# An mLSTM block on eight cores: all input slots loaded and turned first, with gates, queries and modulation interleaved behind them, and five smaller moves

## The chip, the cores and the metric

One Trainium2 chip, all 8 cores; each core runs the same program and computes 128 of the 1024 tokens. The metric is the device time in microseconds (us) of the slowest core, the median of several executions. TensorE is called PE below, VectorE DVE, ScalarE ACT, GpSimd POOL; SP is the engine that issues nearly all DMAs, in one queue.

## The reference

One residual block on x (1024 tokens x 1024 features, fp32), with a modulation vector from c:

```python
mod = silu(c) @ ada_w + ada_b                       # six rows of 1024: sh1, sc1, g1, sh2, sc2, g2
h = rms_norm(x) * (1.0 + sc1) + sh1
proj = h @ w_in                                     # q, k (4 heads x 128), v, o (1024 each), 8 gates
# mLSTM: per head num = sum_s p[t,s] v[s], p = exp(decay) * (q . k), den = sum_s p[t,s]
hc = rms_norm(num / max(|den|, exp(-m))) * norm_w * sigmoid(o)
x = x + g1 * (hc @ w_out)
h = rms_norm(x) * (1.0 + sc2) + sh2
x = x + g2 * ((silu(h @ w_gate) * (h @ w_up)) @ w_down)     # d_ff 2816
out = rms_norm(x) * final_norm_w
```

## The kernel before

A core sees its tokens as 9 **slots** of 128 token rows (`x[s]`, 512 KB each), covering the whole context its own 128 tokens can attend to. The program is written by hand for each engine; every engine runs its list in order and waits on semaphores.

1. **Front.** For each slot ACT sums squares (`square`), DVE scales the slot by the reciprocal root (`xn`), PE turns it (`turn_slot`, L911) and DVE and ACT copy the turned halves out of PSUM into `xT` (`keep_xT`; `DVE_BOTH` names the slots of which DVE copies both halves). sh1 and sc1 come from eight 1 MB pieces `ada0[k]`: PE multiplies piece k by silu(c) (`mod_rows`, L920), DVE copies the rows (`keep_rows`), PE turns them into two columns (`mod_columns`, L930), DVE adds the bias (`mod_cols`), and ACT modulates feature tile k of `xT` (L476, one instruction for all 9 slots). It can begin only when all nine slots are turned, since it covers all of them.
2. **Gates and queries.** `gates(k)` (L942, L944) and `queries(k)` (L956) add feature tile k to the gate rows and to q. Pieces `WQ`, `WQ+1` of the weight `stream` (1 MB each) hold the query weights.
3. q is scaled by DVE (L693), PE makes U = K-weights x q (`u_tile`, L994, 8 tiles, pieces `WK`) and the **output gate** (`output_gate`, L1003, 8 feature tiles k, pieces `WO`, 2 matmuls a tile). Meanwhile ACT and DVE make the decay rows from the gates: tanh, exp, ln, then scans (L699 to L728, 14 steps). PE turns those rows (`row_columns`, L1014 to L1020) behind output-gate tile `ROWS_AFTER`.
4. Scores (L1031) against each slot, DVE multiplies by the decay (`weighted`), PE forms the weighted sums over xn (L1054, 8 feature tiles d) and, behind d = 0, the row sums of p (L1049, 9 matmuls with a matrix of ones). DVE combines (`f_sum`), PE applies the values (L1075).
5. In between DVE adds up the other four modulation rows (`add_rests`, from 24 pieces `rest` and 4 pieces `gate`); PE turns two of them into columns (`mod2_columns`, L1101) and spreads two (`gate_row`, L1096).
6. **Feed-forward.** 33 pieces of 1 MB from `FF` on; ACT casts each to a high part (`split_high`, L447), DVE subtracts for the low part (`low`, L614), PE multiplies in three passes (L900). `up(g, half)` and `down(g)` for 11 groups g.
7. **End.** Norm over the row: two ACT squares, a DVE add, ACT root, DVE reciprocal, two DVE products (L892), two output DMAs.

A matmul of the source in plain fp32 is two matmul instructions in the trace (L1003: 16 in the source, 32 in the trace); the fp32r ones of L900 are one. SP issues its DMAs in the order written, each behind its own semaphore wait: slots and `ada0` in turn, then the stream. A feed-forward piece may land only where something has been read: the first five go where `xn` lies and wait for the last weighted sum.

## Time and profile before

| | us |
|---|---|
| median of 3 runs | 304.13 (301.48 to 328.59) |
| the profiled execution | 303.16 |
| its span, slowest core (core 2) | 301.5 |
| spans of the eight cores | 295.7 to 301.5 |
| PE busy | 269.3 (89% of the span) |
| DVE busy, ACT busy | 195.6, 140.2 |
| moved by DMA | 83.82 MB, mean 278 GB/s |

The page cuts the span into 40 equal slices of 7.54 us and gives, for each, the busy share of the engines in tenths, the granted clock of TensorE and the rate of the DMAs. The chain of waits follows the work that ended last back to its start. A wait is named by what ended it.

### The profile page before, as it was taken

How to read it: one execution, taken by the hardware profiler on the slowest of the kernel's cores; microseconds unless marked ns; L12 is line 12 of the kernel's file. 1: busy time of each engine (PE TensorE's matmuls, PEld its weight loads, DVE VectorE, ACT ScalarE, POOL GpSimd, SP SyncE). 2: the span in 40 equal slices, each digit the busy share in tenths (PEclk: the TensorE clock that was granted, in tenths of full speed). 3: DMA queues.
4: the chain of work that ended last, by engine and by line, in shares of the span. 5: the costliest groups of instructions: out<-in, count | busy, mean ns of one | idle time of the engine just before them, and what ended most of it. 6: DMA issues, size and time to landing. Idle time of an engine off the chain costs nothing.

```text
span 301.5 us, 3692 instructions; the slowest of 8 cores (295.7 to 301.5 us)
## 1 busy us (share of the span) xinstructions
PE 269.3 (89%) x1400; PEld 215.7 (72%) x1400; DVE 195.6 (65%) x249; ACT 140.2 (46%) x182; POOL 18.8 (6%) x41
## 2 busy tenths in 40 slices
PE   0565859998999999999999999999999999999980
PEld 0542635688665888888888878877888888888860
DVE  0464543008928387899788345763988888888945
ACT  5414243955215000196000445366668876666642
POOL 8110000020016000001000000000000000000000
PEclk9998775699998999999999999969999999999997
DMA  7999999999963999999955999999999999970001
GB/s 181 307 330 330 348 342 339 337 338 317 322 234 63 286 307 328 348 353 333 342 184 186 284 315 349 335 312 344 345 339 340 349 340 328 301 315 0 0 0 70
DMA packets 15233, 83.82 MB, mean 278 GB/s; under 512 B 2380, under 2 KB 2540, under 8 KB 7408
## 3 DMA queue, kind: packets, MB, share of 16 engines
q1 hardware_dynamic: 14112, 81.95, 81.1%
q0 software_dynamic: 960, 1.63, 2.6%
q8 instruction: 11, 0.18, 0.2%
q14 instruction: 6, 0.05, 0.1%
q10 hardware_dynamic: 144, 0.01, 0.0%
HBM read 83.04 MB, written 0.52 MB: 277 GB/s over the span
## 4 chain that ended last, share of the span: by engine, by line
PE 81%; DMA 10%; SPq 4%; DVE 2%; ACT 1%; issue 1%; DVEq 0%; ACTq 0%
PE B L900 35%; PE B L1031 10%; PE B L1054 10%; DMA xn<-x 10%; PE B L1003 5%; PE B L1075 5%; PE B L956 3%; PE B L994 3%; SPq L352 2%; PE B L942 1%; SPq L335 1%; PE B L1049 1%; PE B L920 1%; PE B L1101 1%; PE B L1096 1%; PE B L930 1%
## 5 line engine op out<-in xcount | busy, mean ns | idle before, releaser
L614 DVE TENSOR_TENSOR low<-raw,high 128x2048 fp32r<-128x2048 f32 x37 | 83.6, 2288 | 20.5 <-ACT high L447 20.5
L447 ACT CAST high<-raw 128x2048 fp32r<-128x2048 f32 x37 | 69.4, 1911 | 58.3 <-PE B L1031 30.1
L900 PE MATMUL B<-high,h2H 128*128 128x512 f32 x88 | 36.8, 418 | 0.9 <-DVE h2L L853 0.9
L900 PE MATMUL B<-high,h2L 128*128 128x512 f32 x88 | 35.4, 402 | 0.0
L900 PE MATMUL B<-low,h2H 128*128 128x512 f32 x88 | 35.3, 401 | 0.0
L911 PE MATMUL B<-ident,xn 128*128 128x128 f32 x72 | 14.0, 361 | 20.1 <-DVE xn L669 17.5
L1054 PE MATMUL B<-PT,xn 128*128 128x256 f32 x144 | 31.4, 379 | 0.0
L1031 PE MATMUL B<-U,xT 128*128 128x256 f32 (+1 forms) x144 | 31.2, 379 | 0.0
L1031 PEld LDWEIGHTS B<-U,xT 128*128 128x128 f32 x144 | 27.4, 190 | 4.1 <-issue 0.5
L1054 PEld LDWEIGHTS B<-PT,xn 128*128 128x128 f32 x144 | 27.4, 190 | 3.7
L642 DVE SCALAR_TENSOR_TENSOR acc<-rest,cact,acc 128x1024 f32<-128x1024 f32 x22 | 28.2, 1283 | 1.9
L911 PEld LDWEIGHTS B<-ident,xn 128*128 128x128 f32 x72 | 11.4, 187 | 24.4 <-DVE xn L669 13.1
L453 ACT ACTIVATE junk<-xn 128x1024 f32<-128x1024 f32 x9 | 9.5, 1057 | 25.1 <-DMA xn<-x 25.1
L900 PEld LDWEIGHTS B<-high,h2H 128*128 128x128 f32 x88 | 17.2, 195 | 4.8 <-issue 1.5
L900 PEld LDWEIGHTS B<-low,h2H 128*128 128x128 f32 x88 | 17.3, 196 | 3.6 <-issue 0.2
L900 PEld LDWEIGHTS B<-high,h2L 128*128 128x128 f32 x88 | 17.1, 194 | 3.7
L900 PE MATMUL B<-high,aTH 128*128 128x512 f32 x44 | 17.2, 391 | 1.0 <-DVE aTL L875 1.0
L900 PE MATMUL B<-high,aTL 128*128 128x512 f32 x44 | 17.1, 389 | 0.0
L900 PE MATMUL B<-low,aTH 128*128 128x512 f32 x44 | 17.1, 389 | 0.0
L1003 PE MATMUL B<-raw,xT 128*128 128x512 f32 x32 | 15.9, 654 | 0.0
L579 ACT CAST aTH<-B 128x256 fp32r<-128x256 f32 x11 | 4.1, 372 | 24.2 <-PE B L1157 24.2
L1075 PE MATMUL B<-raw,F 128*128 128x256 f32 x64 | 14.2, 381 | 0.0
(169 smaller groups left out, 361.0 us busy)
## 6 DMA issues: line engine op xcount, KB each, us to landing
raw<-stream SPq DMA_DIRECT2D x49, 1024.0 KB, 16.8
rest<-ada_rest SPq DMA_DIRECT2D x24, 512.0 KB, 14.2
ada<-ada_first SPq DMA_DIRECT2D x8, 1024.0 KB, 21.2
xn<-x SPq DMA_DIRECT2D x9, 512.0 KB, 17.1
gate<-ada_gates SPq DMA_DIRECT2D x4, 1024.0 KB, 11.1
nwb<-norm_w POOLq DMA_DIRECT2D x1, 512.0 KB, 7.6
x_own<-x POOLq DMA_DIRECT2D x2, 256.0 KB, 9.5
fwb<-final_w POOLq DMA_DIRECT2D x1, 512.0 KB, 11.8
```

Of the source, the lines that this page charges most:

```text
L447: nc.scalar.copy(highs[i][:], raws[i][:]).then_inc(w_H, 1)
L453: nc.scalar.activation(junk[:], xn[:, s, :], ACT.Square, accum_out=ms[:, s:s + 1]).then_inc(ms_ok, 1)
L614: nc.vector.tensor_tensor(lows[i][:], raws[i][:], highs[i][:].bitcast(F32), ALU.subtract).then_inc(w_L, 1)
L642: nc.vector.scalar_tensor_tensor(acc[m][:], row, cact[:, r:r + 1], acc[m][:], ALU.mult, ALU.add).then_inc(ar_ok, 1)
L900: ins = nc.tensor.matmul(out_ap, lhs[a], rhs[b], start=first and i == 0, stop=last and i == 2, skip_group_check=True)
L911: ins = nc.tensor.transpose(B[(2 * s + j) % 4][:, k * P:(k + 1) * P], xn[:, s, d * P:(d + 1) * P], ident[:])
L956: ins = nc.tensor.matmul(B[6][:, h * P:(h + 1) * P], w[:, k % 4, h, :], own(xT, k), start=k == 0 and h == 0, stop=k == KD - 1, skip_group_ ...
L994: ins = nc.tensor.matmul(as_heads(B[U_BANK[d % 2]][:])[:, :, h, :], w[:, h, d % 4 * P:(d % 4 + 1) * P], qT[:, h, :].rearrange("p (a b) -> ...
L1003: ins = nc.tensor.matmul(B[GATE_BANK[j]][:], own(xT, k), w[:, k % 2, j * HALF:(j + 1) * HALF], start=k == 0, stop=k == KD - 1, skip_group_ ...
L1031: ins = nc.tensor.matmul(score(n), xT[:, k, cols_of(s)], U[:, k, query_cols(s, mixed)], start=k == 0 and SCORE_AT[n][1] == 0, stop=k == KD ...
L1054: ins = nc.tensor.matmul(B[SUM_BANK[d]][:, query_cols(s, mixed)], xn[:, s, d * P:(d + 1) * P], PT[:, p_cols(s)], start=n == 0, stop=n == N ...
L1075: return nc.tensor.matmul(B[HEAD_BANK[h]][:, 0:DV], lhs, w[:, k, :], start=k == 0, stop=k == KD - 1, skip_group_check=True)
```

## The change

- **DMA order (SP).** All nine slots first, then `ada0[0]`, the gate weights, `ada0[1]` to `[3]`, `WQ`, `ada0[4]` to `[7]`, `WQ+1`; before, slots and `ada0` pieces alternated and both query pieces came last.
- **PE and DVE in front.** All slots are turned, then `mod_rows(k)`, `mod_columns(k)`, `gates` and `queries` are interleaved by two tables. Slot 7's first half is copied by ACT.
- **ROWS_AFTER** 4 becomes 2: the rows of the gates are turned behind the third tile of the output gate.
- **Row sums.** DVE adds each slot's weights into a tile `PS` (9 adds of 128 x 256 and a memset); one matmul of 128 x 512 with ones replaces nine of 128 x 256.
- **Second modulation.** `mod2_columns(0)` moves ahead of the weighted sums, and its bias add with it; the two `gate_row(3, j)` move from behind `up(0, 1)` to around `mod2_columns(1)`.
- **First feed-forward piece.** ACT's `split_high(FF)` moves from ahead of the head norms to behind `og_high(3)`; DVE's `low(FF)` moves to the place of `low(FF + 1)`, and `low(FF + 2)` to behind `h2_low`.
- **Norms.** The DVE add of the two partial sums goes; ACT makes a bias column from the first (`mb`) between its squares. At the end DVE multiplies one half by `fwb` beside ACT's second square, and ACT scales it; the halves are sent second half first.

```diff
-DVE_BOTH = (1, 3, 5, 7)
-ROWS_AFTER = 4
+DVE_BOTH = (1, 3, 5)
+ROWS_AFTER = 2
+GATES_WITH = {2: (0,), 3: (1, 2), 4: (3,), 5: (4,), 6: (5,), 7: (6,)}
+Q_WITH = {3: (0, 1), 4: (2,), 5: (3,), 7: (4,)}
...
-MOD2_BANK = (2, 7)
+MOD2_BANK = (5, 7)
...
-G2_BANK = (5, 4)
+G2_BANK = (5, 6)
...
                 sp.dma_start(xn[:, s, :], x[s]).then_inc(x_in[s], 16)
-                if s == 2:
-                    sp.dma_start(wg_raw[:], w_gates).then_inc(wg_in, 16)
-                if s >= 1:
-                    first(s - 1)
-            load(WQ)
+            first(0)
+            sp.dma_start(wg_raw[:], w_gates).then_inc(wg_in, 16)
+            for k in range(1, KD):
+                first(k)
+                if k == 3:
+                    load(WQ)
             load(WQ + 1)
...
-            split_high(FF)
-
             nc.scalar.activation(sd[:, 11:12], eps[:, 0:1], ACT.Sqrt)
...
             og_high(3)
+            split_high(FF)
             split_high(FF + 1)
...
+                if j == 0:
+                    act.wait_ge(n2_ms, 1)
+                    nc.scalar.activation(mb[:, 0:1], ms[:, 10:11], ACT.Identity, bias=eps[:, 0:1], scale=1.0 / D).then_inc(n2_sum, 1)
...
-            nc.scalar.activation(sd[:, 9:10], ms[:, 9:10], ACT.Sqrt, bias=eps[:, 0:1], scale=1.0 / D).then_inc(n2_sd, 1)
+            nc.scalar.activation(sd[:, 9:10], ms[:, 11:12], ACT.Sqrt, bias=mb[:, 0:1], scale=1.0 / D).then_inc(n2_sd, 1)
...
+            act.wait_ge(e_rs, 1)
+            act.wait_ge(e_xf, 1)
+            nc.scalar.activation(xf[:], xf[:], ACT.Copy, scale=rstd[:, 10:11]).then_inc(e_out_act, 1)
...
+            def sum_slots(n):
+                s = ORDER[n]
+                dve.wait_ge(ps_ok, n + 1)
+                dve.wait_ge(p_ok, n + 1)
+                nc.vector.tensor_tensor(PS[:, query_cols(s, mixed)], PS[:, query_cols(s, mixed)], PT[:, p_cols(s)],
+                                        ALU.add).then_inc(ps_ok, 1)
...
-            low(FF)
             dve.wait_ge(den_mm, 1)
...
+            low(FF)
             low(FF + 1)
-            low(FF + 2)
...
-            mod_columns(KD - 2)
-            mod_rows(KD - 1)
-            mod_columns(KD - 1)
-            for k in range(KD):
-                gates(k)
-                if k < KD // 2:
-                    queries(k)
-            for k in range(KD // 2, KD):
-                queries(k)
+            pe.wait_ge(c_act, 1)
+            mod_rows(0)
+            mod_rows(1)
+            pe.wait_ge(small_ok, 1)
+            mod_columns(0)
+            mod_columns(1)
+            for k in range(2, KD):
+                mod_rows(k)
+                gates(GATES_WITH[k][0])
+                mod_columns(k)
+                for g in GATES_WITH[k][1:]:
+                    gates(g)
+                for q in Q_WITH.get(k, ()):
+                    queries(q)
+            gates(KD - 1)
+            for q in range(5, KD):
+                queries(q)
...
+            mod2_columns(0)
             for d in range(KD):
+                if SUM_BANK[d] == MOD2_BANK[0]:
+                    pe.wait_ge(md_ok, 1)
...
-                    for n in range(NSLOT):
-                        ins = weight_sum(n)
-                    ins.then_inc(rs_mm, 1)
+                    pe.wait_ge(ps_ok, NSLOT + 1)
+                    nc.tensor.matmul(B[ROWSUM_BANK][:], ones[:], PS[:], start=True, stop=True).then_inc(rs_mm, 1)
...
-            mod2_columns(0)
+            gate_row(3, 0, G2_BANK, g2_mm)
             mod2_columns(1)
+            gate_row(3, 1, G2_BANK, g2_mm)
...
             up(0, 1)
-            for j in range(2):
-                gate_row(3, j, G2_BANK, g2_mm)
```

The order on SP, the front of the program, before: slots (`xn`), gate weights, `ada` pieces, then the stream (the first two `raw` are `WQ` and `WQ+1`).

```order
L352 DMA xn<-x 128x1024
L335 DMA ada_5_61<-ada_first 128x2048
L352 DMA xn<-x 128x1024
L335 DMA ada_6_62<-ada_first 128x2048
L352 DMA xn<-x 128x1024
L335 DMA ada_7_63<-ada_first 128x2048
L332 DMA raw_149<-stream 128x2048
L332 DMA raw_150<-stream 128x2048
```

And in the change, the same place from the slots on:

```order
L357 DMA xn<-x 128x1024 x9
L340 DMA ada_0_56<-ada_first 128x2048
L359 DMA wg_raw<-w_gates 128x288
L340 DMA ada_1_57<-ada_first 128x2048
L340 DMA ada_2_58<-ada_first 128x2048
L340 DMA ada_3_59<-ada_first 128x2048
L337 DMA raw_152<-stream 128x2048
L340 DMA ada_4_60<-ada_first 128x2048
L340 DMA ada_5_61<-ada_first 128x2048
L340 DMA ada_6_62<-ada_first 128x2048
L340 DMA ada_7_63<-ada_first 128x2048
L337 DMA raw_153<-stream 128x2048
```

The last slot moves ahead of seven `ada` pieces, and the last `ada` piece moves behind one query piece.

PE in front, before, from the last slot on (`ident,xn` turns a slot, `ada,cact` is `mod_rows`, `sel,rows` is `mod_columns`, `xT,wgc` the gates, `xT,raw` the queries):

```order
L911 MATMUL B<-ident,xn 128x128 x8
L930 MATMUL B<-sel,rows_75 128x1 x2
L920 MATMUL B<-ada_6_62,cact 32x256 x8
L930 MATMUL B<-sel,rows_75 128x1 x2
L920 MATMUL B<-ada_7_63,cact 32x256 x8
L930 MATMUL B<-sel,rows_75 128x1 x2
L942 MATMUL B<-xT,wgc 32x288 x3
L942 MATMUL B<-xT,wgc 32x160
L944 MATMUL B<-xT,wgc 32x128
L956 MATMUL B<-xT,raw_149 128x128 x4
```

In the change, from the last `ada` piece on:

```order
L936 MATMUL B<-ada_7_63,cact 32x256 x8
L958 MATMUL B<-xT,wgc 32x288 x3
L958 MATMUL B<-xT,wgc 32x160
L960 MATMUL B<-xT,wgc 32x128
L946 MATMUL B<-sel,rows_75 128x1 x2
L972 MATMUL B<-xT,raw_153 128x128 x4
L958 MATMUL B<-xT,wgc 32x288 x3
L958 MATMUL B<-xT,wgc 32x160
L960 MATMUL B<-xT,wgc 32x128
L972 MATMUL B<-xT,raw_153 128x128 x12
```

Before, eight gate tiles and eight query tiles stand behind the last `ada` piece; now two gate tiles and four query tiles do.

PE around the first weighted sum (`PT,xn`), before, where the nine matmuls with ones stand behind it:

```order
L1054 MATMUL B<-PT,xn 128x256 x7
L1049 REGISTER_ALU
L1049 MATMUL B<-PT,ones 128x256
L1049 REGISTER_ALU
L1049 MATMUL B<-PT,ones 128x256
L1049 REGISTER_ALU
L1049 MATMUL B<-PT,ones 128x256 x7
```

And in the change:

```order
L1068 MATMUL B<-ones,acc_78 128x1 x8
L1074 REGISTER_ALU
L1074 MATMUL B<-PT,xn 128x256
L1074 REGISTER_ALU
L1074 MATMUL B<-PT,xn 128x256
L1074 REGISTER_ALU
L1074 MATMUL B<-PT,xn 128x256 x7
L1091 MATMUL B<-PS,ones 128x512
```

The nine are one now, and eight matmuls of one column (`mod2_columns(0)`) stand ahead of the sum.

## Rows read from the trace of the kernel before

**Rows 1.** Span and mean granted clock of the slowest and the fastest core.

```profile
core 2: 301.5 us, clock 0.937
...
core 4: 295.7 us, clock 0.964
```

**Rows 2.** The page's 40 slices of 7.54 us: granted clock, DMA rate.

```profile

...
GB/s 181 307 330 330 348 342 339 337 338 317 322 234 63 286 307 328 348 353 333 342 184 186 284 315 349 335 312 344 345 339 340 349 340 328 301 315 0 0 0 70
```

**Rows 3.** The chain of waits of core 2: start us, us, what, instructions.

```profile
13.37 29.17 DMA xn<-x
...
47.68 1.91 PE B L920 x16
...
65.32 3.78 PE B L956 x32
...
69.87 7.74 PE B L994 x64
77.61 8.59 PE B L1003 x20
...
88.74 7.04 PE B L1003 x12
...
130.75 3.88 PE B L1049 x18
...
190.56 3.46 PE B L1101 x32
...
196.24 8.29 PE B L900 x24
204.52 1.72 PE B L1096 x4
```

**Rows 4.** The same chain on core 4, the fastest.

```profile
64.05 7.74 PE B L994 x64
```

**Rows 5.** Timeline of core 2's front: start us, us, engine, line, out<-in, instructions.

```profile
36.58 0.51 PE L930 MATMUL B<-sel,rows 128*128 128x1 f32 x4
...
37.02 1.07 PE L920 MATMUL B<-ada,cact 128*32 128x256 f32 x16
...
50.72 10.02 ACT L476 ACTIVATE xT<-xT,mod 128x1152 f32<-128x1152 f32 x8 [3.91 <-DVE xT L662]
...
61.44 0.69 PE L942 MATMUL B<-xT,wgc 128*32 128x288 f32 x8
...
62.06 1.16 PE L956 MATMUL B<-xT,raw 128*128 128x128 f32 x8
```

**Rows 6.** Timeline, the decay rows: first ACT step and last DVE step.

```profile
65.38 0.50 ACT L483 ACTIVATE gates_tanh<-B,bcol 128x288 f32<-128x288 f32 x1 [3.35 <-PE B L944]
...
82.92 0.20 DVE L728 SCALAR_TENSOR_TENSOR thr_row<-cB,M 4x64 f32<-4x64 f32 x1
```

**Rows 7.** Stretches of 2 us on core 2: length, PE busy, clock, DMA share, GB/s.

```profile
56.00:58.00 2.00, 2.00 (x13) 0.50 1.00 340
...
90.00:92.00 2.00, 2.00 (x4) 0.50 0.00 0
```

**Rows 8.** Timeline of ACT and DVE where the feed-forward begins.

```profile
205.42 0.58 ACT L590 COPY g2b<-B 128x512 f32<-128x512 f32 x1 [0.47 <-PE B L1096]
...
206.76 1.91 ACT L447 CAST high<-raw 128x2048 fp32r<-128x2048 f32 x1
...
208.70 2.29 DVE L614 TENSOR_TENSOR low<-raw,high 128x2048 fp32r<-128x2048 f32 x1 [3.31 <-ACT high L447]
...
210.91 0.42 DVE L875 TENSOR_TENSOR aTL<-B,aTH 128x256 fp32r<-128x256 f32 x1
```

**Rows 9.** Timeline of the end.

```profile
296.86 0.16 DVE L885 TENSOR_TENSOR ms<-ms 128x1 f32<-128x1 f32 x1 [0.79 <-ACT junk L598]
...
298.36 1.01 SPq L373 DMA_DIRECT2D out<-x  x2
```

More of the change, by code:

```diff
@@ L159, in build @@
         fwb = at("fwb", [P, D], RW + 8192)
+        xf = at("xf", [P, HALF], RW)
         g2b = at("g2b", [P, D], RW + 12288)
@@ L599, in _ @@
                                      accum_out=ms[:, 10 + j:11 + j]).then_inc(e_ms, 1)
+                if j == 0:
+                    act.wait_ge(e_ms, 1)
+                    nc.scalar.activation(mb[:, 1:2], ms[:, 10:11], ACT.Identity, bias=eps[:, 0:1], scale=1.0 / D).then_inc(e_sum, 1)
+            act.wait_ge(e_ms, 2)
             act.wait_ge(e_sum, 1)
-            nc.scalar.activation(sd[:, 10:11], ms[:, 9:10], ACT.Sqrt, bias=eps[:, 0:1], scale=1.0 / D).then_inc(e_sd, 1)
+            nc.scalar.activation(sd[:, 10:11], ms[:, 11:12], ACT.Sqrt, bias=mb[:, 1:2], scale=1.0 / D).then_inc(e_sd, 1)
+            act.wait_ge(e_rs, 1)
+            act.wait_ge(e_xf, 1)
+            nc.scalar.activation(xf[:], xf[:], ACT.Copy, scale=rstd[:, 10:11]).then_inc(e_out_act, 1)
         @block.vector
@@ L669, in _ @@
                 nc.vector.tensor_scalar(xn[:, s, :], xn[:, s, :], rstd[:, s:s + 1], None, ALU.mult).then_inc(xn_ok, 1)
[L670 to L675 removed]
                 if s >= 1:
                     keep_xT(s - 1)
[L678 to L687 removed]
+            dve.wait_ge(b1_ok, 1)
+            keep_xT(NSLOT - 1)
+            keep_rows(0)
+            mod_cols(0)
+            dve.wait_ge(bif_in, 32 * NQUAD)
+            nc.vector.tensor_scalar(bcol15[:], bcol[:], 1.0 / CAP, None, ALU.mult).then_inc(small_ok, 1)
+            dve.wait_ge(b2_mm, 1)
+            nc.vector.tensor_scalar(b2[:, 0:KD], B[6][:, 0:KD], 1.0, None, ALU.add)
+            nc.vector.tensor_copy(b2[:, KD:2 * KD], B[6][:, KD:2 * KD]).then_inc(b1_ok, 1)
+            for k in range(1, KD):
                 keep_rows(k)
@@ L754, in _ @@
                 weighted(n)
-                add_rests(ROWS_WITH.get(n, 0))
+                if n < NSLOT - 1:
+                    add_rests(ROWS_WITH.get(n, 0))
+                sum_slots(n)
+            dve.wait_ge(b1_ok, 2)
+            dve.wait_ge(md_mm, 1)
+            nc.vector.tensor_tensor(mod2[:, 0:KD], B[MOD2_BANK[0]][:, 0:KD], b2[:, 0:KD], ALU.add).then_inc(md_ok, 1)
             add_rests(len(rest_left) - KD)
@@ L845, in _ @@
             dve.wait_ge(md_mm, 2)
-            dve.wait_ge(b1_ok, 2)
-            for m in range(2):
-                nc.vector.tensor_tensor(mod2[:, m * KD:(m + 1) * KD], B[MOD2_BANK[m]][:, 0:KD], b2[:, m * KD:(m + 1) * KD],
-                                        ALU.add).then_inc(md_ok, 1)
+            nc.vector.tensor_tensor(mod2[:, KD:2 * KD], B[MOD2_BANK[1]][:, 0:KD], b2[:, KD:2 * KD], ALU.add).then_inc(md_ok, 1)
             def h2_low(d):
@@ L860, in _ @@
             h2_low(KD - 1)
-            todo = list(range(FF + 3, NITEM))
+            todo = list(range(FF + 2, NITEM))
             def low_up_to(i):
@@ L883, in _ @@
                 nc.vector.tensor_tensor(x2[:, cols], x2[:, cols], x1[:, cols], ALU.add).then_inc(e_x, 1)
-            dve.wait_ge(e_ms, 2)
-            nc.vector.tensor_tensor(ms[:, 9:10], ms[:, 10:11], ms[:, 11:12], ALU.add).then_inc(e_sum, 1)
+            dve.wait_ge(fw_in, 16)
+            dve.wait_ge(e_x, 2)
+            nc.vector.tensor_tensor(xf[:], x2[:, HALF:D], fwb[:, HALF:D], ALU.mult).then_inc(e_xf, 1)
             dve.wait_ge(e_sd, 1)
@@ L888, in _ @@
             dve.wait_ge(e_rs, 1)
-            dve.wait_ge(fw_in, 16)
-            for j in range(2):
-                cols = slice(j * HALF, (j + 1) * HALF)
-                nc.vector.scalar_tensor_tensor(x2[:, cols], x2[:, cols], rstd[:, 10:11], fwb[:, cols], ALU.mult,
-                                               ALU.mult).then_inc(e_out, 1)
+            nc.vector.scalar_tensor_tensor(x2[:, 0:HALF], x2[:, 0:HALF], rstd[:, 10:11], fwb[:, 0:HALF], ALU.mult,
+                                           ALU.mult).then_inc(e_out, 1)
         @block.tensor
@@ L1045, in _, with mod2_columns @@
             pe.wait_ge(e_arg, NSLOT)
-            def weight_sum(n):
-                s = ORDER[n]
-                return nc.tensor.matmul(B[ROWSUM_BANK][:, query_cols(s, mixed)], ones[:], PT[:, p_cols(s)], start=n == 0,
-                                        stop=n == NSLOT - 1, skip_group_check=True)
+            def mod2_columns(m):
+                pe.wait_ge(ar_ok, (m + 1) * KD)
+                for d in range(KD):
+                    ins = nc.tensor.matmul(B[MOD2_BANK[m]][:, d:d + 1], acc[m][:, d * P:(d + 1) * P], ones[:, 0:1], start=True, stop=True)
+                ins.then_inc(md_mm, 1)
             def weighted_sum(n, d):
@@ L1097, in gate_row @@
                                  stop=True).then_inc(done, 1)
-            def mod2_columns(m):
-                for d in range(KD):
-                    ins = nc.tensor.matmul(B[MOD2_BANK[m]][:, d:d + 1], acc[m][:, d * P:(d + 1) * P], ones[:, 0:1], start=True, stop=True)
-                ins.then_inc(md_mm, 1)
             def og_turn(h):
@@ L1173, in _ @@
             up(0, 1)
-            for j in range(2):
-                gate_row(3, j, G2_BANK, g2_mm)
             for g in range(1, NG + 1):
```

44 lines of the change are left out of this document (13 added, 31 removed).

## Prediction

> **What bounds the kernel now.** I read the cores first. The slowest ends at 301.5 us and the fastest at 295.7 [rows 1]. Then the slices: the DMAs run at 330 to 348 GB/s from 15 us on, fall to 63 in the thirteenth slice, and carry nothing in the three slices from 271 to 294 us [rows 2]. So the last 1 MB pieces lie ready long before PE wants them, and transfers do not set the end. The granted clock is low in slices 4 to 8. Third, the chain of waits [rows 3, 4]. From U (L994) on it lies on PE nearly without a break, and it is the same length on every core: core 2 starts L994 at 69.87 and ends 231.6 later, core 4 starts it at 64.05 and ends 295.7 - 64.05 = 231.65 later. The whole 5.8 us between the two is made before L994. Anything that lets L994 start earlier on the slowest core moves the end by as much, as long as what PE consumes later still comes.
>
> In front the chain goes over the last slot, which lands at 13.37 + 29.17 = 42.54 us, because seven `ada0` pieces of 1 MB stand ahead of it in SP's queue [rows 3]. Only when it is turned can ACT modulate, 1.25 us a tile [rows 5]; only then come the gates and queries, the last four query tiles alone 3.78 us [rows 3], and PE runs part of this at half clock (0.50 at 56 to 58 us) [rows 7].
>
> **The front after the change, step by step.** When does a piece land? The slices give the bytes carried: 181, 307, 330, 330, 348 GB/s times 7.54 us are 11.28 MB at 37.7 us, and 342 GB/s to 42.54 us makes 12.95 MB [rows 2]. Ahead of and with the last slot stand 9 slots (4.72 MB), 7 `ada0` (7.34) and the gate weights (0.15), together 12.2. A piece thus lands when the bytes up to it plus 0.7 MB are through. I keep that rule and the same rates:
>
> - slots, 4.72 + 0.7 = 5.4 MB: 20.3 us. At an estimated 2 us of ACT and DVE work a slot, all is turned near 26.
> - `ada0[2]` 8.7 MB: 30.4. `ada0[3]`: 33.4. `WQ`: 36.3. `ada0[4]`: 39.4, then one every 3.1 us; `ada0[7]` 15.0 MB: 48.7. `WQ+1` 16.06 MB: 51.7.
>
> The first ends well before ACT may modulate tile 0 (28 to 29 us, behind `ada0[1]`), so from there the work goes with the pieces. For one piece PE needs 1.07 (L920) + 0.6 (gates) + 0.5 (L930) + 0.95 (a query tile, 3.78 / 4) = 3.1 us at full clock [rows 3, 5], as long as a piece takes to land. DVE's copy of the rows is behind the gate tile. The tail is: rows 48.7 to 49.8, gates(6) 50.4, columns 50.9, bias and modulation of tile 7 to 52.4; queries(4) waits for `WQ+1` and ends 52.7, gates(7) 53.3, three query tiles 56.15, and 0.77 for q's scaling (the last queries end at 69.10, L994 starts at 69.87) [rows 3]. **L994 starts at 56.9**, 13.0 earlier than on core 2 and 7.2 than on core 4 [rows 3, 4].
>
> That is with PE at full clock. Before, L994 starts between 64.05 [rows 4] and 69.87 [rows 3], by how long PE spent at 0.50; a stretch of L920 takes 1.91 us there for 1.07 [rows 3, 5]. Now two gate and four query tiles stand behind the last piece, where eight and eight stood, so I take a third of that spread for the slowest core, 2.0 us: **58.9**.
>
> The rate is what the trace shows, 340 GB/s [rows 2]. The Trainium skill ("DMA: Bandwidth & Descriptors", Specifications) gives about 358 GB/s as the HBM limit of one core; by it `WQ+1` would land at 49.7 instead of 51.7 and the front would end up to 2 us earlier. I use the row.
>
> **Behind L994.** The terms against the 231.6 us:
>
> 1. *Rows of the gates.* From the end of the gates to the last decay row 83.12 - 65.32 = 17.8 us pass [rows 3, 6]. That chain starts now at 53.3 and ends at 71.1. PE reaches `row_columns` at 56.9 + 7.74 + 3 x 1.72 (L1003: 8.59 / 20 x 4 a tile) = 69.8 [rows 3]. Before it came 3.1 us after the rows; now it waits **+1.3**. Behind it on PE are five output-gate tiles and all scores. Bounds: 0 if PE is slow in front, 2.
> 2. *mod2_columns(0)* stands on PE ahead of the weighted sums: half of 3.46 us [rows 3], **+1.73**. Before, it stood in a wait and cost nothing.
> 3. *Row sums.* 18 instructions of 3.88 go [rows 3]; two of L1096's shape come, 1.72 / 2 = 0.86 [rows 3]: **-3.02**. DVE's nine adds of 0.42 (as L875's 128 x 256 [rows 8]) lie in its waits for scores; the last is done before PE ends the first weighted sum, 3.9 us. Uncovered, each would cost 0.42.
> 4. *gate_row(3)* goes from ahead of `up(1, 0)`: -1.72. In its new place 0.86 + 1.73 + 0.86 = 3.45 fill the wait that 3.46 filled [rows 3], nothing. But ACT frees later: its two 0.58 copies still follow the first silu, so the cast for `down(0)` starts at 206.1 instead of 206.76, `low` follows to 210.3 and `aTL` to 210.75 [rows 8], where PE now arrives at 210.2. It waits 0.65: **-1.07**.
> 5. *Second norm*: a DVE add like L885 (0.16 [rows 9], and a handover) goes, **-0.2**. The late `split_high(FF)` costs nothing: ACT and DVE do as many pieces before x1 as before, and `low(FF + 2)` falls in DVE's idle 3 us ahead of the first silu.
> 6. *End*: the same add, and one product less ahead of SP; the second output issue starts about 298.5 instead of 299.0 [rows 9]: **-0.5**.
> 7. *Supply.* `rest` pieces 12 on wait for DVE's adds, which wait for `row_columns`. Before, the queue ran dry at 87 and stood at 0 at 90 to 92 [rows 7]. Now `row_columns` ends near 74, the adds begin near 77, and 28.0 MB issued by then keep the queue busy to 89: no gap. The value weights and `gate` pieces then land relative to PE as before, and the feed-forward pieces still wait for the last weighted sum. 0.
>
> The sum is +1.3 + 1.73 - 3.02 - 1.07 - 0.2 - 0.5 = -1.8. The span is 58.9 + 231.6 - 1.8 = 288.7. The profiled execution took 303.16 for a span of 301.5, 1.7 more: 290.4. That execution lies 1.0 below the median of 304.13 and between the two faster of the runs shown, so I predict 290.5.
>
> **Costs that no row shows.** After `row_columns` (2.5 us of small matmuls) the clock falls to 0.50 [rows 7], and 12 L1003 take 7.04 for 12 x 0.43 = 5.16 [rows 3]: 1.9 us. `mod2_columns(0)` is 1.7 us of one-column matmuls; the same fall behind it would cost 0 to 1.9. I take 0, as it is shorter. In the other direction, the first 24 feed-forward matmuls take 8.29 [rows 3], where 24 x 512 columns at 2.4 GHz are 5.1; the two `gate_row` in the wait may keep the clock up, 0 to -3. I take 0, since PE still waits there with small work.
>
> **The rivals.**
> - *PE goes through the front at half clock.* Each piece asks 6 us of PE against 3.1 of landing. From `ada0[7]` on alone: 48.7 + 1.9 + 1.2 + 1.0 + 1.9 + 1.2 + 5.7 + 0.8 = 62.4, no wait in item 1: 62.4 + 231.6 - 3.1 + 1.7 = 292.6. If it lasts from `ada0[4]` on, pieces 4 to 6 take 6.2 + 6.2 + 4.3 from 39.4 to 56.1 and the last 13.7: L994 at 69.8 and the end at 300.0; between the two, 296. For: core 2 was still at 0.50 at 56 to 58 us [rows 7]. Against: by then its gates and queries ran without a gap, and the last four query tiles went at full clock (3.78 [rows 3]). The skill says the same ("TensorE: Matmul & The Clock Gate", Part 1: the throttled state is the default and activity releases it). Chance 0.18 for 292 to 297.
> - *The clock falls behind `mod2_columns(0)`.* 290.4 + 1.9 = 292.3. Chance 0.12.
> - *The gain is given back by transfers.* If the value weights or feed-forward pieces came no earlier than now, PE would wait for them and end near 301.5. Against: the dry stretch at 87 to 96 us, about 3 MB, is what the earlier adds fill. Chance 0.04, 301.5.
> - *Slower.* The front's half clock lasts from the slots through L994: by the above L994 starts near 72 and takes 15.5 instead of 7.7: 72 + 231.6 - 3.1 + 7.7 + 1.7 = 309.9. It decides only if PE stays at 0.50 to about 87 us. Chance 0.02.
>
> **How the numbers follow.** The forecast has 0.64: 287 to 293.5 (core start 56.9 and no wait in item 1 below; above, one of the unknown costs). The range 286.5 to 297 takes in the first two rivals. A measurement of this kernel can tell about 2% from no change, 6.1 us, so faster means under 298. All cases but the late ones of the first rival, the third and the fourth lie there: faster 0.93, same 0.05, slower 0.02.
>
> **What would show it.** In the changed profile: L994's start per core (57 to 60); the modulation of tile 0 near 29 us and of tile 7 near 52; a PE wait of 1 to 2 us ahead of `row_columns`; the row-sum matmul 0.86; no stretch at 0 GB/s near 90; the part behind L994 near 229.8 on every core. Wrong would be: L994 past 62 on some core, PE waiting for a stream piece, or the later part above 232.

## Result: slower by the median, and where the profile puts it

| | runs | median us | lowest to highest |
|---|---|---|---|
| before | 4 | 314.38 | 301.48 to 328.59 |
| change | 4 | 318.97 | 318.19 to 319.36 |

The ratio is 1.052 (95%: 1.032 to 1.073): slower. Here and below a ratio is taken over a kernel's executions in the faster of two states, so this one sets the change's 318.19 and 318.94 beside before's 301.48 and 304.13; the ratio of the two medians is 1.015. The forecast was 290.5, range 286.5 to 297.0. The profiled execution took 318.19. Its cores (span and mean granted clock of each) fall into two groups:

```profile
core 0: 285.1 us, clock 0.984
core 1: 290.2 us, clock 0.962
core 2: 316.4 us, clock 0.871
core 3: 313.6 us, clock 0.885
core 4: 289.6 us, clock 0.956
core 5: 285.7 us, clock 0.991
core 6: 315.5 us, clock 0.863
core 7: 311.2 us, clock 0.877
```

Four cores end at 285 to 290 us, where the forecast put them (288.7). Four end at 311 to 316, and they are the pairs (2, 3) and (6, 7). Before, all eight ended within 6 us of each other [rows 1]. The page's slices of core 2 (7.9 us each; granted clock in tenths, DMA rate):

```profile
PEclk9999589998788888688888888888888999999999
...
GB/s 136 342 325 351 328 349 332 346 308 324 301 296 322 351 340 344 263 266 186 86 179 58 304 319 338 341 359 303 358 343 345 339 334 349 348 15 2 0 0 66
```

Before, the clock of the slices was this:

```profile
PEclk9998775699998999999999999969999999999997
```

The DMAs answer to [rows 2] with the dry stretch gone, as predicted; the queue is empty from slice 36 on, so transfers don't set the end. But the clock stands at 8 tenths or less from slice 11 to slice 31. Stretches of core 2 (length, PE busy, granted clock, DMA share, GB/s) show the edges, and a fall to 0.50 inside:

```profile
84.00:85.00 1.00, 1.00 (x4) 1.00 1.02 290
85.00:86.00 1.00, 1.00 (x4) 0.88 1.02 363
86.00:87.00 1.00, 1.00 (x3) 0.81 0.95 318
...
131.00:132.00 1.00, 1.00 (x4) 0.50 0.90 377
...
248.00:249.00 1.00, 1.00 (x6) 0.96 1.03 377
249.00:250.00 1.00, 1.00 (x7) 1.00 1.00 320
```

So from about 85.4 to 248.2 us core 2 gets 0.81 of full speed, with 3.4 us at 0.50 from 130.6 on. 0.81 is a level that stands in no row of before; its windows showed 1.00 and 0.50. Cores 6 and 7 have it from 87.3 to 87.5 on. Core 0 never does. The two chains of waits, from the decay columns on (start us, us, what), are the change's cost in one picture. Core 0:

```profile
71.60 0.69 PE B L1032 x9
...
74.19 10.48 PE B L1021 x20
84.67 31.08 PE B L1049 x144
115.75 1.68 PE B L1068 x16
117.43 3.99 PE B L1074 x18
121.42 0.86 PE B L1091 x2
122.28 27.20 PE B L1074 x126
...
183.67 5.74 PE B L916 x24
```

Core 2, the same work:

```profile
74.66 0.69 PE B L1032 x9
...
78.32 11.87 PE B L1021 x20
90.19 37.81 PE B L1049 x144
...
130.00 6.17 PE B L1074 x18
...
137.22 33.09 PE B L1074 x126
```

L1049 are the scores (before L1031), L1074 the weighted sums (before L1054). The 144 scores take 37.81 for 31.08. From the first score to the end core 2 needs 316.4 - 90.19 = 226.2 us and core 0 285.1 - 84.67 = 200.4: on a core, 0.81 costs 26 us, the fall to 0.50 inside it included. The time is that of the slowest core, so one pair at 0.81 is enough to make a run of 289 one of 315. The median of 319 is a median of runs with at least one such pair. The four runs of before in this comparison were 301.48, 304.13, 324.64 and 328.59: the same split, on which the forecast's 304.13 lay on one side. Beside before's two long runs the change's 319 is the shorter time.

The reader who takes "slower" as a fact about the change's instructions would be wrong, and so would one who puts it down to chance. The experiments are about which of the two it is.

### The profile page after: what moved, and what is told of

Same layout as the page of the kernel before. It is cut to its first block, busy times and chain, and to the rows that moved or that the text cites. A ratio compares the mean times of both kernels' runs of the same rounds, so it can differ in the third digit from the quotient of the medians.

```text
span 316.4 us, 3687 instructions; the slowest of 8 cores (285.1 to 316.4 us)
## 1 busy us (share of the span) xinstructions
PE 287.6 (91%) x1384; PEld 228.9 (72%) x1384; DVE 197.9 (63%) x256; ACT 142.1 (45%) x186; POOL 17.9 (6%) x41
## 4 chain that ended last, share of the span: by engine, by line
PE 80%; DMA 7%; DVE 5%; ACT 3%; SPq 2%; issue 2%; ACTq 0%
PE B L916 34%; PE B L1074 12%; PE B L1049 12%; DMA ada<-ada_first 7%; PE B L1097 5%; PE B L1021 4%; PE B L936 2%; SPq L357 2%; PE B L972 2%; PE B L1118 1%; PE B L946 1%; PE B L1068 1%; PE B L958 1%; PE B L1038 1%; PE B L1176 1%
## 5 line engine op out<-in xcount | busy, mean ns | idle before, releaser
L1074 PE MATMUL B<-PT,xn 128*128 128x256 f32 x144 | 39.6, 448 | 0.0
L1049 PE MATMUL B<-U,xT 128*128 128x256 f32 (+1 forms) x144 | 38.0, 436 | 0.0
L1074 PEld LDWEIGHTS B<-PT,xn 128*128 128x128 f32 x144 | 32.8, 229 | 6.6 <-issue 0.6
L1049 PEld LDWEIGHTS B<-U,xT 128*128 128x128 f32 x144 | 32.0, 222 | 6.3 <-issue 0.6
L927 PE MATMUL B<-ident,xn 128*128 128x128 f32 x72 | 11.6, 319 | 13.3 <-DVE xn L686 13.3
L927 PEld LDWEIGHTS B<-ident,xn 128*128 128x128 f32 x72 | 9.7, 165 | 14.9 <-issue 10.0
L527 ACT ACTIVATE junk_h<-B 128x256 f32<-128x256 f32 x4 | 1.5, 384 | 42.1 <-PE B L1097 42.1
L483 ACT ACTIVATE xT<-xT,mod 128x1152 f32<-128x1152 f32 x8 | 10.8, 1347 | 19.4 <-DVE mod L641 19.4
L1097 PE MATMUL B<-raw,F 128*128 128x256 f32 x64 | 17.3, 438 | 0.0
L1021 PE MATMUL B<-raw,xT 128*128 128x512 f32 x32 | 17.3, 702 | 0.0
```

Source lines behind the costliest of these rows:

```text
L483: nc.scalar.activation(xT[:, k, :], xT[:, k, :], ACT.Identity, scale=mod1[:, 2 * k:2 * k + 1], bias=mod1[:, 2 * k + 1:2 * k + 2]).then_inc ...
L927: ins = nc.tensor.transpose(B[(2 * s + j) % 4][:, k * P:(k + 1) * P], xn[:, s, d * P:(d + 1) * P], ident[:])
L1021: ins = nc.tensor.matmul(B[GATE_BANK[j]][:], own(xT, k), w[:, k % 2, j * HALF:(j + 1) * HALF], start=k == 0, stop=k == KD - 1, skip_group_ ...
L1049: ins = nc.tensor.matmul(score(n), xT[:, k, cols_of(s)], U[:, k, query_cols(s, mixed)], start=k == 0 and SCORE_AT[n][1] == 0, stop=k == KD ...
L1074: ins = nc.tensor.matmul(B[SUM_BANK[d]][:, query_cols(s, mixed)], xn[:, s, d * P:(d + 1) * P], PT[:, p_cols(s)], start=n == 0, stop=n == N ...
L1097: return nc.tensor.matmul(B[HEAD_BANK[h]][:, 0:DV], lhs, w[:, k, :], start=k == 0, stop=k == KD - 1, skip_group_check=True)
```

## Experiments

Below, a pair (cores 0 and 1, 2 and 3, and so on) is counted as at 0.81 when the mean clock of its two cores over an execution is under 0.90. "Pairs 4 of 20" means five executions of four pairs. Executions on one chip are set beside those of before on that chip, since the chips differ greatly; runs in one table share before's executions where the same ones are given. Names in bold are the runs' labels.

### Front alone, later parts alone, transfers held, rows later (chip 15)

**e1_front_only**: the kernel before with SP's order, PE's and DVE's front and `DVE_BOTH` of the change.

```
-            for s in range(NSLOT):   slots and first(s - 1) by turns, load(WQ) last
+            first(0) ... first(7) behind the slots, load(WQ) behind first(3)
+GATES_WITH = {2: (0,), 3: (1, 2), ...}   Q_WITH = {3: (0, 1), 4: (2,), 5: (3,), 7: (4,)}
```

> The kernel before with only the front of the change (DMA order, slots turned first, gates and queries interleaved, DVE_BOTH). What is to be told apart: which part brings the stretch at a granted clock of 0.81 that cores 2, 3, 6 and 7 of the changed kernel show from 85 to 248 us. Theory A (the front brings it, since dense matmuls now begin while the DMAs still run at 300 GB/s and more): some cores at 0.81 from about 90 us for about 160 us, time 318 to 322. Theory B (one of the later parts brings it): no core at 0.81, L994 starts between 55 and 62 us on every core, time 291 to 294.

**e2_old_front**: the change with before's front. The reverse of the diff above.

> The changed kernel with the front of the kernel before; all later parts of the change stay (ROWS_AFTER 2, row sums on DVE, mod2 and gate rows moved, late split, norms). Theory A: no core at 0.81, and the later parts alone give -1.8 us by the prediction's items, 300 to 302. Theory B: cores at 0.81 again, 320 or more.

**e3_hold_rest**: the change, with the later modulation pieces held back until the first score.

```
+                if n == 6:
+                    sp.wait_ge(s_mm, 1)
```

> The changed kernel with SP waiting for the first score before the seventh rest piece, so that the DMA queue runs dry from about 79 us until the scores have begun, as it did at 87 to 96 us in the kernel before. Theory C (0.81 comes because the DMAs run at full rate while the dense matmuls of gate and scores set in): no core at 0.81, 290 to 294. Theory D (the transfers have no part in it, the matmuls' own density does it): 0.81 on some cores from about 85 us as in the change, 317 to 320.

**e4_rows4**: `-ROWS_AFTER = 2` `+ROWS_AFTER = 4`, as before the change.

> The changed kernel with ROWS_AFTER 4 instead of 2. By item 1 of the prediction the wait ahead of row_columns goes (1.7 us on core 2), so -1 to -2 us at the same clock. If the earlier decay work of ACT, DVE and POOL beside the output gate had brought the 0.81, it would be gone here: 289 to 292; if not, 316 to 319.

| run | median us | all, us | ratio (95%) | pairs at 0.81 |
|---|---|---|---|---|
| before | 303.59 | 302.01 to 306.66 | | 0 of 28 |
| e1_front_only | 296.14 | 294.88, 295.7, 296.14, 315.85, 333.05 | 0.975 (0.971 to 0.979) | 4 of 20 |
| e2_old_front | 309.3 | 298.83, 299.07, 319.54, 321.98 | 0.986 (0.981 to 0.991) | 2 of 16 |
| e3_hold_rest | 308.96 | 300.26 to 316.16 | none | 3 of 24 |
| e4_rows4 | 289.01 | 288.46, 289.01, 289.01, 312.28 | 0.953 (0.949 to 0.957) | 1 of 16 |

Two things follow. Without 0.81 both halves gain, 7.6 us for the front and about 4.2 for the rest (by the ratios), and the change with `ROWS_AFTER = 4` is at 289.0, under the forecast. With every variant some pairs get 0.81 where before had none of 28. e1's theories named 318 to 322 or 291 to 294; its three executions without such a pair took 294.9 to 296.1. e3 fits neither of its theories: pairs got 0.81 though the transfers were held, and without one it took 300.3 to 305.8, since holding them costs some 10 us by itself. The chain of e4_rows4 (core 2) shows what `ROWS_AFTER = 4` spares:

```profile
68.87 8.59 PE B L1021 x20
77.46 0.65 PE B L1032 x9
...
80.00 7.04 PE B L1021 x12
87.05 31.08 PE B L1049 x144
```

PE goes from L1021 to the columns without a wait, and the 12 matmuls behind them take 7.04, as before [rows 3], where the change waits 1.7 us and loses more to the half clock (below, in e18).

### Is it the kernel or the chip (chip 12)

**e5_change_again** (unaltered) and **e6_rows4_again** (e4's kernel), then **e7_before_self** (the kernel before against itself) and **e8_change_third** (unaltered).

> The changed kernel, unaltered, beside ROWS_AFTER 4. Theory E (the stretch at 0.81 comes with the chip and the moment to any of these kernels, as one execution of e4 had it on cores 6 and 7 and three did not): most executions here show no core at 0.81 and take 290 to 292, and those that do take 312 to 319. Theory F (ROWS_AFTER 2 brings it): all executions at 316 to 319 again, beside e6 at 289.

> ROWS_AFTER 4 again, beside the changed kernel on the same chip: 288 to 290 without a core at 0.81 by either theory; by theory F in nearly every execution, by theory E as often as the changed kernel.

> The kernel before, unaltered, to have its trace on the chip where the others run. If cores at a granted clock of 0.81 are seen: theory G (the stretch at 0.81 is the same 160 us long whatever the kernel, and the loss on a core is what PE had to do in it) gives a stretch from shortly after the scores begin, 95 to 100 us, to about 255, and a core 22 to 28 us longer than its neighbours without it; theory H (its end is at a set time near 248 us) gives a shorter stretch, about 150 us. If none is seen: spans of 295 to 302.

> The changed kernel beside it. Theory E (0.81 comes with the chip and the moment): without 0.81 on any core 290 to 292 against 302 to 304 of before; with it 318 to 320 against 325. Theory F (the change brings it): 318 to 320 even where the kernel before shows none in all its executions.

| run | median us | before, median | ratio (95%) | pairs at 0.81 | before's pairs |
|---|---|---|---|---|---|
| e5_change_again | 319.58 | 325.36 | none | 21 of 24 | 21 of 44 |
| e6_rows4_again | 315.39 | 325.36 | none | 19 of 24 | 21 of 44 |
| e7_before_self | 327.0 | 327.18 | 0.999 (0.992 to 1.006) | 29 of 40 | 31 of 48 |
| e8_change_third | 318.8 | 327.18 | 0.973 (0.965 to 0.981) | 19 of 20 | 31 of 48 |

On this chip every execution of before has a pair at 0.81, and it takes 324 to 331. Here the change takes 2.7% less (1.9 to 3.5%, so that 2% is not cleared), though its pairs get 0.81 more often: once one pair has it, more of them cost nothing. e7's cores (span, clock) in the profiled execution:

```profile
core 0: 300.3 us, clock 0.947
...
core 2: 322.8 us, clock 0.876
...
core 4: 325.6 us, clock 0.862
...
core 6: 295.6 us, clock 0.958
```

and its stretches of core 2 (columns as above):

```profile
94.00:95.00 1.00, 1.00 (x6) 0.98 1.11 180
95.00:96.00 1.00, 1.00 (x5) 0.81 0.97 102
...
255.00:256.00 1.00, 1.00 (x7) 0.96 0.86 254
256.00:258.00 2.00, 2.00 (x10) 1.00 1.04 324
```

In the unchanged kernel 0.81 lasts from 94.9 to 255.2, 160 us. In the change it lasted from 85.4 to 248.2. Wherever a trace shows its beginning ahead of 100 us, it lasts 158 to 163 us. The length is nearly the same with other work under it, so it doesn't look like the load of some stage; what differs is what sets it off and when. But it isn't the only length. Seven pairs in six executions without a trace have a mean clock of 0.81 to 0.84 over 319 to 332 us (e1, e5, e6, e11, e13, e18), lower than the 0.85 to 0.89 that one such stretch gives: there it was longer or came twice. In e7 it began 3.0 to 4.2 us after the first score (91.32 on core 2). In the traces of the change it begins at 83.8 to 90.5, often ahead of the first score (90.19 above).

### Is it what the scores hold, the front, or the later parts (chip 10)

**e9_zero_scores**: the change with U, the scores' weights, copied with a factor of zero, which leaves the attention out of the result and keeps every instruction.

```
-                nc.scalar.copy(U[:, d, :], B[U_BANK[d % 2]][:])
+                nc.scalar.activation(U[:, d, :], B[U_BANK[d % 2]][:], ACT.Copy, scale=0.0)
```

> The changed kernel with U multiplied by zero when ACT copies it, so that all scores, and with them the weights and their sums, are zero; every instruction stays, with its size and its waits (this leaves the attention itself out). Theory I (the 0.81 is a limit on current, which the data of the dense matmuls draw): no core goes to 0.81 near 88 us even where the kernel before and the change do; time 289 to 292, or, if the value or feed-forward matmuls trip it later, a stretch that begins only after 165 us. Theory J (the instructions alone do it, whatever their data): 0.81 from 84 to 91 us on most cores, 317 to 320.

**e10_front_again** and **e11_old_front_again**: the kernels of e1 and e2.

> Front of the change alone, again, to count how many core pairs go to 0.81 beside the change. Theory K (the front raises the share of such pairs, since it makes the cores reach their dense part closer together and with the DMAs running): the share is near that of the change (57 of 68 pairs so far where the chip showed it at all) and not that of before (81 of 132). Time with 0.81: 321 to 324, without: 294 to 296.

> The later parts alone, again, for the same count. Theory K: a share of pairs near that of before. Theory L (ROWS_AFTER 2 or the other later parts raise it): a share near that of the change. Time with 0.81: 320 to 323, without: 298 to 299.

| run | median us | lowest to highest | ratio (95%) | pairs at 0.81 |
|---|---|---|---|---|
| before | 324.16 | 300.68 to 329.47 | | 7 of 44 |
| e9_zero_scores | 318.05 | 315.55 to 319.87 | 1.056 (1.042 to 1.069) | 10 of 16 |
| e10_front_again | 315.49 | 295.04 to 318.34 | 0.978 (0.969 to 0.986) | 7 of 32 |
| e11_old_front_again | 322.2 | 299.26 to 334.09 | none | 7 of 24 |

The ratio of e9 sets executions with such pairs beside before's without any. With zero scores core 5 still goes to 0.81, at 85.9 us, ahead of its first score at 86.87:

```profile
85.00:86.00 1.00, 1.00 (x3) 0.98 0.97 266
86.00:87.00 1.00, 1.00 (x4) 0.81 1.05 250
```

So the values of the scores are not what sets it off, and the theory that they are fell. The theories that the front alone, or the later parts alone, raise the share to the change's lost ground: 7 of 32 and 7 of 24 stand little above before's 7 of 44. They didn't fall, since the change itself didn't run on this chip; the nearest to it there is e9, 10 of 16.

### What runs at once where it begins (chip 14)

**e12_change_fourth** (unaltered), **e13_hold_rest_again** (e3's kernel) and **e14_late_adds**:

```
-ROWS_WITH = {-1: 4, 1: 4, 3: 4, 5: 4, 7: 2}
+ROWS_WITH = {-1: 0, 1: 6, 3: 4, 5: 4, 7: 4}
```

which takes DVE's first four sums of the modulation pieces out of the stretch ahead of the scores.

> The changed kernel, for the share of core pairs at 0.81 on the chip where e13 and e14 run: well above that of the kernel before there. Time with 0.81 on any pair 316 to 320, without 290 to 292.

> The changed kernel with the rest pieces held back, so that no transfer runs from about 79 us until the first score. Theory M (the share rises because the DMAs now run at full rate while PE comes back to full clock behind row_columns): the share falls to that of the kernel before. Theory N (the transfers do not matter): the share stays at that of e12. It costs 10 to 15 us in itself, as e3 did: 300 to 306 without 0.81.

> The changed kernel with DVE's first four adds of rest rows moved from ahead of the first score product (82 to 87 us, where the 0.81 sets in) to behind the second (about 92 us). Theory O (DVE's wide adds beside PE at full clock tip it): the stretch at 0.81 begins later, past 92 us, or on fewer pairs than in e12. Theory P (they do not matter): onset at 84 to 89 us and a share as in e12. The move itself costs less than 1 us.

| run | median us | lowest to highest | pairs at 0.81 | executions with no such pair |
|---|---|---|---|---|
| before | 303.87 | 301.95 to 329.02 | 8 of 68 | 10 of 17 |
| e12_change_fourth | 318.31 | 317.78 to 318.9 | 18 of 24 | 0 of 6 |
| e13_hold_rest_again | 315.77 | 302.75 to 327.34 | 14 of 48 | 4 of 12 |
| e14_late_adds | 316.93 | 298.85 to 317.97 | 11 of 32 | 1 of 8 |

The change against before is 1.048 (1.046 to 1.051) here: the first result again, on a chip where before mostly has no pair at 0.81. This is the clearest evidence that the change raises the share: 8 of 68 to 18 of 24. Taking either the transfers or DVE's adds out of the stretch around 84 us more than halves it, with PE's instructions untouched, though both also move work behind that stretch. Neither brings it back to before's. Since one pair decides an execution, the median hardly moves (315.77 and 316.93).

Both also cost time of their own: without a pair at 0.81 e13 takes 302.75 to 305.19, as expected after e3, and e14 298.85, where less than 1 us had been expected. e14's chain (core 0, which kept full clock) shows why:

```profile
111.11 19.77 DMA rest<-ada_rest
...
132.21 19.35 DMA gate<-ada_gates
```

DVE's sums free the buffers of `rest`. Begun later, they let the pieces in later, and the chain goes over their transfers.

### Versions meant to be better than both (chip 9)

**e15_spread_rows**: `ROWS_AFTER = 3`, and `row_columns` cut in four, each part behind one of the output-gate tiles 3 to 6.

```
-                if k == ROWS_AFTER:
-                    row_columns()
+                if ROWS_AFTER <= k < ROWS_AFTER + 4:
+                    row_part(k - ROWS_AFTER)
```

**e16_spread_late**: that and e14's edit. **e17_rows4_third**: e4's kernel.

> The changed kernel with the 18 small matmuls of row_columns cut into four parts, behind output-gate tiles 3 to 6, instead of one block behind tile 2. Both ways: the wait ahead of the block (1.7 us) and the stretch at half clock behind it (1.9 us) go, so 286 to 288 in executions without 0.81. Theory Q (the return from half clock beside DVE, ACT and POOL work tips it): the share of pairs at 0.81 falls well below three quarters. Theory R (it does not matter): the share stays as the change's, and the median is 314 to 317.

> e15 with DVE's first adds moved behind the second score product as in e14. If the parts add up, the lowest share of all versions with the new front, at or under that of the kernel before, and 286 to 289 without 0.81.

> ROWS_AFTER 4 for the share on this chip: 288 to 290 without 0.81, 312 to 316 with it. By theory Q a share between that of e15 and of the change, since the block and the half clock stay but come 3.4 us later; by theory R as high as e15's.

| run | median us | lowest to highest | ratio (95%) | pairs at 0.81 |
|---|---|---|---|---|
| before | 304.76 | 303.0 to 306.0 | | 0 of 44 |
| e15_spread_rows | 289.35 | 288.89 to 290.41 | 0.950 (0.947 to 0.953) | 0 of 24 |
| e16_spread_late | 295.3 | 294.36 to 310.79 | 0.970 (0.967 to 0.973) | 1 of 28 |
| e17_rows4_third | 290.14 | 288.83 to 291.48 | 0.955 (0.951 to 0.958) | 0 of 24 |

Both e15 and e17 beat before by 5% where the clock stays up. e15's chain also goes over `rest` and `gate` transfers, so with the rows out of the way the streams begin to bind. That may be the 1.4 us by which it missed its expectation (not shown). e16, expected at 286 to 289, takes 295.3: e14's edit costs its 6 us here too, and the parts don't add up. Whether either lowers the share of pairs at 0.81 can't be told here, where before has none.

### The change on a chip that leaves it alone (chip 4)

**e18_change_fifth** (unaltered).

> The changed kernel once more. If the kernel before has no pair at 0.81 on this chip: theory Q (ROWS_AFTER 2 is what tips it) says pairs at 0.81 in most executions and a median of 317 to 319 for the change; the other reading (a chip that does not show it for before does not show it for the change) says none and 290 to 292. If the kernel before has such pairs, the share is what counts: three quarters or more for the change.

It took 292.93, 292.94, 293.0, 293.59, 314.78 and 324.77, before 302.9 to 306.64 (11 runs); pairs 3 of 24 and 0 of 44. The ratio is 0.964 (0.961 to 0.968). Neither reading foresaw this: most executions have no such pair, and yet two have. Its profiled execution (292.94) has every core at 289.2 to 291.2 us and none at 0.81, so that the forecast's steps can be read from it. The chain of core 0, the slowest:

```profile
9.27 22.41 DMA ada<-ada_first
...
52.82 1.36 ACT xT L483
...
76.06 0.69 PE B L1032 x9
...
76.81 2.56 PE B L1038 x16
79.36 11.38 PE B L1021 x20
90.75 31.08 PE B L1049 x144
...
189.76 5.72 PE B L916 x24
```

and three of its stretches (columns as above): half clock in the front, half clock behind the columns of the decay rows, and the place where the DMAs had stood still:

```profile
30.00:32.00 2.00, 1.22 (x8) 0.50 0.98 319
80.00:82.00 2.00, 2.00 (x3) 0.50 0.91 303
90.00:92.00 2.00, 2.00 (x9) 1.00 0.95 195
```

## Why the prediction was wrong

**The step that failed** is the one from one core's chain to the time: "it is the same length on every core", and with it "The span is 58.9 + 231.6 - 1.8 = 288.7". The 231.6 us hold only while PE is granted the clock of the profiled execution. On half the cores of the changed kernel's profile the part behind L994 took 251 to 256 (core 2: 316.4 - 60.0), because 160 us of it ran at 0.81. The forecast knew two levels of the clock, looked for the lower one in the front, and priced no rival with a third. Two of its own numbers could have raised the question: before's runs spread from 301.48 to 328.59, where the profiled execution's cores differ by 5.8 us, and the higher one had no row to explain it. With a chance for "one pair at 0.81", at 289 + 26 = 315 us, the forecast would have had its rival on the slower side; "Slower", by half clock through L994, was another mechanism and didn't happen.

**The front nearly held.** L1012 (before L994) starts at 57.1 to 60.7 us in the first profile and 59.6 to 61.7 in e18, against 57 to 60 predicted. The modulation of tile 0 starts at 28.98 us on core 2, near 29 as predicted. The piece of tile 2 landed at 31.1 to 31.7, then PE ran at 0.50 to about 42 us on core 2 and 43.6 on core 0 of e18. That is the half-clock rival's beginning, but it ended before `ada0[4]`'s work. It left PE behind the pieces, though: core 0 of e18 takes up `ada0[4]` at 43.9 and `ada0[7]` at 52.5 us, where the forecast had them land at 39.4 and 48.7 and PE follow each, and from 43.6 on its chain waits for no piece. Tile 7's modulation then came at 55.7 instead of 52. Part of that, 0.6 us, is a wait that the sum left out: `mod_columns(7)` stands behind gates(6), which wait for tile 6's modulation, 1.36 us [rows 5 had 1.25]. So the term that was too small is the 2.0 us allowed for half clock: 61.4 - 56.9 = 4.5 us were lost on that core.

**Item 1, the wait ahead of the rows**: predicted +1.3, measured 1.73 on core 2 and 1.72 in e18 (0.51 to 1.94 over the cores of the first profile). Right as to the wait, and what it costs besides was missed: the ten output-gate matmuls that then run at 0.50 take longer than before's. 20 L1021 took 11.38 in e18 for about 8.6 at full clock, 2.8 us where before lost 1.9 [rows 3], and the columns themselves (L1038) 2.56 instead of 1.84. From L1012 to the first score core 0 of e18 needs 29.35 us, where before needed 95.79 - 69.87 = 25.9: +3.4 for the +1.3 of the forecast. e4 and e17 show the sum: 289 to 290 with the columns where they had been, 293 with the change's place (on three chips, with before at 303.6 to 304.8).

**Items 2 and 3**: L1068 takes 1.68 (predicted 1.73), the row sum L1091 0.86 (0.86). Behind `mod2_columns(0)` the next 18 matmuls take 3.99 on core 0, as at full clock: the second rival (clock falls there) didn't happen on the cores that keep full clock, none of twelve in the first profile and e18. On core 2 it did happen: 6.17, where 0.81 alone would make 3.99 x 1.22 = 4.9, and the clock is 0.50 at 131 to 132. All four cores at 0.81 of that profile show it.

**Items 4 to 6 and the open gain.** From the first score to the end the change needs 200.4 us on core 0 and 200.45 in e18, before 301.5 - 95.78 = 205.7 on core 2 [rows 3]: -5.3 where the items give 1.73 - 3.02 - 1.07 - 0.2 - 0.5 = -3.06. The rest is the gain that the forecast bounded by 0 to -3 and took as 0: the first 24 feed-forward matmuls take 5.72 for 8.29. The second norm gave 0.17 of its 0.2 us (2.05 to 1.88 from the last x1 add to PE's next work), the end about 0.2 of its 0.5. The wait for `aTL` ahead of `down(0)`, predicted 0.65, is there too: 0.30 in e18's timeline of PE (the last number: idle before, and its releaser).

```profile
201.46 0.47 PE L916 MATMUL B<-high,aTH 128*128 128x512 f32 x1 [0.30 <-DVE aTL L893]
```

On the cores at 0.81 it is the same: 226.2 for 231.5 in e7 (322.8 - 91.32). So the change saves some 5 us behind the first score at either clock.

**Item 7**: 195 GB/s at 90 to 92 us, where 0 had stood [rows 7]. The dry stretch is gone. No wait for a stream piece is in the chain of e18's core 0; on core 5 one in front is, for query weights that landed at 56.2 us (forecast 51.7). Behind L994 no chain of e18 waits for a piece. The third rival fell.

**Where the steps meet**: 61.4 + 29.35 to the first score + 200.45 = 291.2 in e18, against 288.7; 292.9 to 293.6 against 290.5. The sum without 0.81 was within 3.1 us and inside the range. For the part behind L994 that is luck: it took 291.2 - 61.4 = 229.8, exactly as forecast, because 2.1 us missed in item 1 and 2.2 missed behind the first score cancel. The time of the comparison lay outside, because the case that the sum described came in only 4 of the 29 executions of the unaltered change (6, 6, 5, 6 and 6), all four on one chip.

**What raised the share** is shown in part. The six us ahead of the first score differ (length, busy time of PE, PEld, DVE, ACT and POOL, granted clock, DMA share, GB/s). Before, core 2:

```profile
89.79:95.79 6.00, 6.00 (x12) 2.51 (x11) 5.66 (x12) 3.59 (x11) 5.23 (x6) 0.77 0.09 20
```

The change, core 0:

```profile
78.67:84.67 6.00, 6.00 (x15) 2.65 (x15) 4.02 (x4) 0.19 (x1) 1.85 (x2) 1.00 1.01 330
```

In the trace of before every core goes through this stretch at a mean of 0.72 to 0.82, and the DMAs at anything from 20 to 321 GB/s. In the change's, the cores that never see 0.81 go at 0.99 to 1.00 with 306 to 340 GB/s: moving the columns forward moved the half clock away from the scores, and the earlier sums filled the dry stretch. The variants of chip 14 take one of these away, and the share of pairs falls; the rows below them come from other chips and can be read only beside the last column:

| kernel | PE clock in that stretch | GB/s | pairs at 0.81 | before's, same chip |
|---|---|---|---|---|
| change (e12) | 1.00 until 0.81 | 309 to 349 | 18 of 24 | 8 of 68 |
| transfers held (e13) | 1.00 | 66 to 89 | 14 of 48 | 8 of 68 |
| first sums moved away (e14) | 1.00, DVE idle | 311 to 354, in the 3 us after it 94 to 295 | 11 of 32 | 8 of 68 |
| front alone (e10) | 0.72 on six cores | 311 to 353 | 7 of 32 | 7 of 44 |
| old front (e11) | 0.97 to 1.00 | 143 to 361 | 7 of 24 | 7 of 44 |
| rows later (e6) | 0.72 to 0.80 on six cores | 321 to 354 | 19 of 24 | 21 of 44 |
| change (e18) | 0.98 to 1.00 | 297 to 329 | 3 of 24 | 0 of 44 |

Shown, then: it isn't the values of the scores, and on chip 14 fewer transfers or less of DVE there lowers it. That neither the front alone nor the later parts alone bring the whole rise is likely, not shown, as the change ran on neither of their chips. That the combination of a full clock, full transfers and DVE's sums is what counts is my reading of the table, and other traces say that it is neither enough nor needed. In e18's profile all eight cores have all three and none falls to 0.81. e6 has the half clock ahead of the scores on six cores and all four pairs at 0.81. In e7 cores 4 and 5 fall to 0.81 behind a stretch with only 35 and 51 GB/s, at a clock of 1.00. DVE's busy time by itself isn't it, as before has more of it (5.66 for 4.02). Nor is it that the cores reach the scores close together: they do so within 1.9 us in e18's profile, where none falls, and within 6.6 in e12's, where all do (88.9 to 90.8 and 83.7 to 90.3). Over the comparisons the change's pairs were at 0.81 in 17 of 24, 21 of 24, 19 of 20, 18 of 24 and 3 of 24, and before's on the last four 21 of 44, 31 of 48, 8 of 68 and 0 of 44. Why one chip has none and another more than half with the same program stays open. So does what `ROWS_AFTER = 2` adds (19 of 24 without it against 21 of 24).

## What to carry to other kernels

Before a sum of microseconds becomes a time, ask at which granted clock the rows were taken and whether all runs shown can have had it: a spread between runs that is larger than that between the profiled cores is a second mechanism, and needs a rival with a price. With eight cores the slowest sets the time, so an event that strikes one pair in three or four decides the median: in e13 14 of 48 pairs left 4 of 12 executions without one. The same kernel was 3.6% faster than before on chip 4 and 4.8% slower on chip 14. Filling a dry stretch of the DMAs next to the densest stage of PE may not be free of risk even where nothing waits for it (18 of 24 pairs in e12, 14 of 48 with the transfers held in e13).
